# Two attention heads on the two halves of the TensorE array, with the gate, the mask and the row minimum rearranged

## The chip, the cores and the metric

One core of a Trainium2 chip runs the kernel. The metric is the device time in microseconds; lower is better. The median of three runs before is 1534.74 us (1532.22 to 1535.27).

## The reference, cut to what matters

The model has two layers and works on 512 prompt tokens and 64 sample tokens at once. Each layer has 12 mixer heads of 64 columns, 4 heads that read 256 memory tokens, an output projection, and a gated FFN. Layer 0 uses attention with a forget gate, layer 1 stick-breaking attention:

```python
def fox_block(q, k, v, cq, ck, qpos, kpos):          # layer 0
    s = einsum('bqhd,bkhd->bhqk', q, k) * SCALE
    s = s + cq[..., :, None] - ck[..., None, :]      # cumulated log forget gates
    p = softmax(where(kpos <= qpos, s, -inf))
    return einsum('bhqk,bkhd->bqhd', p, v)

def sb_block(q, k, v, qpos, kpos):                   # layer 1
    z = einsum('bqhd,bkhd->bhqk', q, k) * SCALE
    mask = kpos < qpos
    u = where(mask, log_sigmoid(-z), 0.0)
    rest = cumsum(u, axis=3, reverse=True) - u
    a = where(mask, exp(log_sigmoid(z) + rest), 0.0)
    return einsum('bhqk,bkhd->bqhd', a, v)
```

Prompt queries see prompt keys; the 64 sample queries see 512 cached keys and their own 64. Memory heads have a plain softmax over 256 keys. Everything is float32.

## The kernel before, in words

Activations lie feature-major: 128 features on the partitions, 576 tokens (64 sample, 512 prompt) along the free axis. A projection is a "tile" of 128 output features: 8 steps over the features, each with three products (high times high, high times low, low times high, `passes`, L690) for two halves of the tokens. The weights of a tile are a slab: SP loads it into `w_raw` (`slab`, L431), ScalarE makes `w_hi` (`high`, L994), GpSimd makes `w_lo` (`low`, L565).

Attention runs in calls, each for two heads: two memory calls and then six pair calls in each layer (`calls`). The order of the work is written out by hand, per engine; the engines meet at semaphores. A call has nine units: `u` 0 to 3 are the four 128-query blocks of head 0, 4 to 7 those of head 1, and 8 holds the sample queries of both heads. A block i sees (i+1) x 128 keys. In each unit TensorE

1. does some pieces of fill (`fill`): a piece is one of the 8 steps of a projection tile, six products, and the three tiles of a pair call are q, k and v of the next pair; `spread` says how many pieces each unit has;
2. transposes the probabilities of the unit before (`turn`, L774), after `probs_ready`;
3. makes the scores of the unit two later (`scores`, L760) into one of two banks, `score[:, u % 2]`, after `score_free` says that the unit two before it has been read.

Value products (`values`, L802) run once per head: head 0's in unit 5 of its call, head 1's in unit 0 of the next, the sample's (`values_sample`, L813) in unit 1 of the next. Both heads' queries lie in `qz[par]`, 128 rows with the other head's half zero, so a score product uses all 128 rows of the array; a value product uses all 128 columns, of which 64 are the head's, and the evictions `out_high` and `out_low` take those 64 rows.

Between the score product and the transpose a unit goes through ScalarE and VectorE:

- layer 0 (`front`): VectorE adds the gates (L1386, per-query scalar `cq` and a row `ckb` of keys), adds the causal mask to the diagonal block (L1392), frees the bank, takes the row minimum (L1395); ScalarE's exponential (L1086) with its row sum; VectorE's reciprocal and scaling (`normalize`, L1402);
- layer 1: ScalarE's softplus (three operations, L1073, L1076, L1078); VectorE's front: an add (L1361), a reverse scan (L1364), a subtraction (L1368), after which the bank is free; ScalarE's exponential (L1084). The mask is a bfloat16 product onto the score bank (L766);
- memory calls: VectorE copies the scores (L1377), frees the bank and takes the minimum, and the rest is as in layer 0.

ScalarE also copies each transposed unit out of PSUM (`copy_turned`, L1092). Its order in unit u is: softplus of unit u+1, exponential of u, copy of u-1, then `high` of the next slab in units where a tile starts.

SP's queue (`cache`, L442 on) loads a pair's cached keys `kb`, cached values `vcs` and, in layer 0, the gate rows `gates` and `ckbs`, all after the whole output of the call two before.

Of the kernel before, what the change touches and what calls it, by code (L numbers as in the profile page):

```python
# [99 lines left out]
def build(nc, x_t, mem_t, w_mkv, w_in, w_f, w_out, w_gu, w_dn, gains, b_f, ck, cv, clf, cmk, cmv,  # L100
# [4 lines left out]
    def sb(name, shape, dt=F32, stack=ctx):  # L105
# [19 lines left out]
    mask_b = sb("mask_b", [P, P + DEC], BF16)  # L125
# [4 lines left out]
    cq = sb("cq", [P, QT, HEADS])  # L130
    cq_s = sb("cq_s", [P, PAIRS])
# [3 lines left out]
    qz = [at(f"qz{i}", [P, 2, TOK]) for i in range(2)]  # L135
# [8 lines left out]
    pt = at("pt", [P, QT, SEQ])  # L144
# [4 lines left out]
    ckbs = [at(f"ckbs{i}", [P, KEYS_S]) for i in range(2)]  # L149
    cum = at("cum", [HEADS, PAST + TOK])  # L150
# [4 lines left out]
    dup = sb("dup", [HEADS, P], F32, region)  # L155
# [21 lines left out]
    spare = [tile[:, 0:SLAB] for tile in (qz[0][:, :, :].rearrange("p h c -> p (h c)"),  # L177
                                          qz[1][:, :, :].rearrange("p h c -> p (h c)"), kb[0], kb[1],
                                          vcs[:, :, :, :].rearrange("p i j c -> p (i j c)"),
                                          vs[:, :, :, :].rearrange("p i j c -> p (i j c)"))]  # L180
    mvt = pt[:, :, 0:N_MEM]
    m_sum = sumsq[:, 0:N_MEM]
    m_sq = pt[:, :, :].rearrange("p j (a c) -> p (j a) c", a=2)
# [110 lines left out]
    class Call:  # L294
# [5 lines left out]
        def __init__(self, layer, half, par, mem=False, tiles=(), spread=(0,) * UNITS, fill=0):  # L300
# [8 lines left out]
            start = 2 * DEPTH + 1 + layer * LAYER_ROUNDS  # L309
            self.round = a * MEM_ROUNDS + start if mem else \  # L310
                a * PAIR_ROUNDS + (start + MEM_PAIRS * (MEM_ROUNDS - PAIR_ROUNDS))
            self.out = (a + layer * ATTNS) * 3
# [45 lines left out]
    def calls(eng, layer, call):  # L358
# [16 lines left out]
        with eng.Fori(0, (PAIRS - 2) // 2) as i:  # L375
# [46 lines left out]
    def _(sp):  # L422
# [10 lines left out]
        def cache(layer, half, par, mem):  # L433

            c = Call(layer, half, par, mem)
            at_least(sp, out_ready, 0 if layer == 0 and mem else c.out - 3)
            if mem:
# [5 lines left out]
                .then_inc(cache_in[par], 16)  # L443
            sp.dma_start(vc[par][:, :, :], cv[layer, bass.ds(c.pair, 1)].rearrange("a p (j c) -> (a p) j c", j=QT)) \
                .then_inc(cache_in[par], 16)
            if layer == 0:
# [4 lines left out]
                for hd in range(2):  # L451
# [4 lines left out]
                                 row[:, 0:KEYS_S].to_broadcast([HD, KEYS_S])).then_inc(cum_in[par], 16)  # L456

# [15 lines left out]
        for layer in range(DEPTH):  # L473
# [13 lines left out]
            for t in range(2, 8):  # L487
                slab(s0 + t, t % 2, w_in[layer, t])
                if t in (5, 6):
                    cache(layer, 1, t - 5, False)  # L490
            with sp.Fori(0, (PAIRS - 2) // 2) as i:
                for par in range(2):
                    for c in range(3):
# [3 lines left out]
                        if c == 1:  # L497
                            cache(layer, i + 2, par, False)
# [61 lines left out]
    def _(pool):  # L560
# [16 lines left out]
        def zero_rows(layer):  # L577
# [3 lines left out]
            for par in range(2):  # L581
                tiles += [qz[par][HD:P, 0, :], qz[par][0:HD, 1, :], qs[par][HD:P, 0:DEC], qs[par][0:HD, DEC:]]
# [99 lines left out]
    def _(pe):  # L682
# [58 lines left out]
        def scores(c, u):  # L741

            if u == 0:
                pe.wait_ge(qkv_ready, c.qk)
            sample = u == 2 * QT
            hd, i = divmod(u, QT)
            if sample:
                pe.wait_ge(cache_in[c.par], c.caches)
                query = qs[c.par][:, :]
                if not c.mem:  # L750
                    pe.wait_ge(out_free, c.out + 1)
                keys, own = kb[c.par], 0
            else:
                query = qz[c.par][:, hd, DEC + i * P:DEC + (i + 1) * P]
                keys, own = (mk[:, c.layer, c.par, :], 0) if c.mem else (kb[c.par], KEYS_S)
            pe.wait_ge(score_free, c.use + (u - 1))
            parts = c.parts(u)
            for n, (out, cols) in enumerate(parts):
                masked = c.stick and n == len(parts) - 1
                mm = pe.matmul(out, query, keys[:, own + cols.start:own + cols.stop],  # L760
                               start=True, stop=not masked)
            if c.stick:

                mask = mask_b[:, P:] if sample else mask_b[:, 0:P]
                out, width = parts[-1][0], mask.shape[-1]
# [953 lines left out]
```

## Time and profile before

| | |
|---|---|
| median of 3 runs | 1534.74 us |
| the profiled execution | 1533.26 us |
| its span | 1531.5 us |
| TensorE busy | 1446.4 us, 94% |
| VectorE busy | 987.9 us, 65% |
| ScalarE busy | 645.4 us, 42% |
| GpSimd busy | 539.0 us, 35% |
| attention, layer 0 | 66 to 312 us |
| attention, layer 1 | 794 to 1055 us |

The span is the time from the first to the last instruction in one profiled execution; the device time has 1.8 us more around it. Matmul ends are modelled, so products that are shown to overlap follow one another at the distance of their starts.

### The profile page before, as it was taken

The page shows a single profiled execution, that of the slowest core. Times are in us where ns is not written, and L with a number is a line of the kernel's source. Part 1 is how long each engine was busy: PE and PEld are TensorE (multiplying, and loading weights), DVE is VectorE, ACT ScalarE, POOL GpSimd, SP SyncE. Part 2 cuts the span into 40 slices and gives each one's busy share as a digit, 9 for nine tenths or more (in the row PEclk, how much of TensorE's full clock was granted, in tenths as well). Part 3 has the DMA queues.
Part 4 walks back from the last instruction along what each step waited for, and adds up shares of the span by engine and source line. Part 5 has one row for each costly group of instructions (what it writes and reads, how often), then busy time and mean ns, then how long its engine had stood idle before and what let it go on. Part 6 is the DMA issues. An engine that isn't in the chain of part 4 may idle for free.

```text
span 1531.5 us, 26749 instructions
## 1 busy us (share of the span) xinstructions
PE 1446.4 (94%) x10199; PEld 1362.1 (89%) x10199; DVE 987.9 (65%) x1457; ACT 645.4 (42%) x1198; POOL 539.0 (35%) x299
## 2 busy tenths in 40 slices
PE   5899999899999999999899999988999999999996
PEld 5788888799989999999888888877999899999995
DVE  7678777723575558455977666664256755765577
ACT  5454444443342334233535776674423323322343
POOL 1512122134442344234641211111533433533444
PEclk9999999999999999999999999999999999999998
DMA  6223333122322232223220222210222223222212
GB/s 255 71 61 109 125 121 101 48 68 84 103 71 67 81 118 69 70 82 110 63 76 29 86 83 86 84 59 28 94 74 94 70 83 108 78 72 81 102 55 90
DMA packets 49430, 130.55 MB, mean 85 GB/s; under 512 B 5533, under 2 KB 11677, under 8 KB 49217
## 3 DMA queue, kind: packets, MB, share of 16 engines
q1 hardware_dynamic: 44688, 121.23, 24.1%
q10 hardware_dynamic: 4656, 8.21, 1.4%
q8 instruction: 51, 0.84, 0.2%
q14 instruction: 35, 0.28, 0.1%
HBM read 118.85 MB, written 10.57 MB: 85 GB/s over the span
## 4 chain that ended last, share of the span: by engine, by line
PE 72%; DVE 16%; ACT 5%; issue 2%; DMA 1%; DVEq 1%; ACTq 1%; SPq 0%; POOL 0%; POOLq 0%
PE acc L690 54%; DVE d_lo L1567 5%; PE score L958 5%; PE out_ps L802 4%; PE score L760 3%; PE turned L774 2%; DVE x L1576 2%; DVE work_c L1364 2%; PE out_ps L958 1%; ACT w_hi L994 1%; DVE f_lo L1559 1%; DMA w_raw<-in_w_in 1%; PE out_ps L813 1%; DVE work_a L1368 1%; DVE work_a L1361 1%
## 5 line engine op out<-in xcount | busy, mean ns | idle before, releaser
L565 POOL TENSOR_TENSOR w_lo<-w_raw,w_hi 128x1024 fp32r<-128x1024 f32 x142 | 348.6, 2455 | 699.5 <-ACT w_hi L994 699.2
L690 PE MATMUL acc<-xg_hi,w_hi 128*128 128x288 f32 x2048 | 463.6, 308 | 0.8 <-POOL w_lo L565 0.8
L690 PE MATMUL acc<-xg_hi,w_lo 128*128 128x288 f32 x2048 | 438.4, 296 | 0.0
L690 PE MATMUL acc<-xg_lo,w_hi 128*128 128x288 f32 x2048 | 437.8, 295 | 0.0
L690 PEld LDWEIGHTS acc<-xg_hi,w_hi 128*128 128x128 f32 x2048 | 332.2, 189 | 20.9 <-issue 13.5
L690 PEld LDWEIGHTS acc<-xg_hi,w_lo 128*128 128x128 f32 x2048 | 329.6, 189 | 0.0
L690 PEld LDWEIGHTS acc<-xg_lo,w_hi 128*128 128x128 f32 x2048 | 329.2, 188 | 0.0
L994 ACT ACTIVATE w_hi<-w_raw 128x1024 fp32r<-128x1024 f32 x146 | 154.8, 1060 | 375.9 <-PE acc L690 358.4
L958 PE MATMUL score<-f_hi,d_hi 128*128 128x288 f32 x352 | 106.3, 302 | 22.6 <-DVE x L1576 22.3
L1522 DVE TENSOR_TENSOR work_b<-work_b,rstd 128x576 f32<-128x576 f32 x44 | 86.2, 1960 | 39.2 <-ACT work_b L1203 39.2
L958 PE MATMUL score<-f_lo,d_hi 128*128 128x288 f32 x352 | 103.9, 295 | 0.0
L958 PE MATMUL score<-f_hi,d_lo 128*128 128x288 f32 x352 | 103.7, 295 | 0.0
L1092 ACT ACTIVATE pt<-turned 128x256 f32<-128x256 f32 (+3 forms) x128 | 53.7, 419 | 110.7 <-PE turned L774 110.5
L574 POOL TENSOR_TENSOR sumsq<-sumsq,work_c 128x576 f32<-128x576 f32 x34 | 53.6, 1575 | 130.3 <-ACT work_c L1018 129.9
L1548 DVE TENSOR_TENSOR f_lo<-f_new,f_hi 128x576 fp32r<-128x576 f32 (+1 forms) x38 | 73.3, 1929 | 40.2 <-ACT f_hi L1214 40.2
L1567 DVE TENSOR_TENSOR d_lo<-d_sum,d_hi 128x512 fp32r<-128x512 f32 (+1 forms) x96 | 94.0, 984 | 5.5 <-ACT d_hi L1236 4.1
L958 PEld LDWEIGHTS score<-f_hi,d_hi 128*128 128x128 f32 x352 | 66.0, 188 | 29.6 <-DVE d_lo L1567 27.1
L1236 ACT ACTIVATE d_hi<-d_sum 128x512 fp32r<-128x512 f32 (+1 forms) x96 | 56.3, 593 | 70.2 <-PE score L958 46.7
L774 PE MATMUL turned<-cst,work_b 128*128 128x128 f32 x372 | 68.4, 279 | 15.1 <-DVE work_b L1402 10.4
L1536 DVE TENSOR_TENSOR f_new<-acc,work_b 128x576 f32<-128x576 f32 x38 | 28.8, 758 | 82.8 <-PE acc L690 82.8
L1335 DVE TENSOR_TENSOR work_a<-acc,rstd 128x576 f32<-128x576 f32 x44 | 33.2, 755 | 75.4 <-PE acc L690 62.0
L760 PE MATMUL score<-kb,qz 128*128 128x128 f32 (+1 forms) x192 | 69.6, 445 | 9.8 <-DVEq L1370 9.8
(180 smaller groups left out, 2536.1 us busy)
## 6 DMA issues: line engine op xcount, KB each, us to landing
w_raw<-in_w_gu SPq DMA_DIRECT2D x88, 512.0 KB, 3.2
w_raw<-in_w_in SPq DMA_DIRECT2D x40, 512.0 KB, 5.7
w_raw<-in_w_out SPq DMA_DIRECT2D x16, 512.0 KB, 3.3
d_raw<-in_w_dn SPq DMA_DIRECT2D x16, 512.0 KB, 3.8
d_raw<-in_w_dn SPq DMA_DIRECT2D x32, 256.0 KB, 2.7
out_k_o<-kb ACTq DMA_DIRECT2D x12, 288.0 KB, 5.1
out_v_o<-vf_z ACTq DMA_DIRECT2D x12, 288.0 KB, 6.7
kb<-in_ck SPq DMA_DIRECT2D x12, 256.0 KB, 2.7
```

Of the source, the lines that this page charges most:

```text
L565: pool.tensor_tensor(w_lo[par][:, 0:cols], raw(s, par, cols), w_hi[par][:, 0:cols].bitcast(F32), ALU.subtract).then_inc(wlo_made, 1)
L690: mm = pe.matmul(acc[:, tpar, h, 0:c1 - c0], w[par][:, k * P:(k + 1) * P], a[:, c0:c1], start=first and n == 0, stop=last and n == 2)
L760: mm = pe.matmul(out, query, keys[:, own + cols.start:own + cols.stop], start=True, stop=not masked)
L774: mm = pe.transpose(turned[:, j * P:(j + 1) * P], tile[:, j * P:(j + 1) * P], ident)
L802: mm = pe.matmul(out_ps[:, c0:SEQ], val, pt[:, j, c0:SEQ], start=(j == 0), stop=(j == count - 1), skip_group_check=True)
L958: mm = pe.matmul(bank, w, a[:, f, k, :], start=(k == 0 and q == 0 and r in (0, 1, 3)), stop=(k == kts - 1 and q == 2), skip_group_check=True)
L994: act.activation(w_hi[par][:, 0:cols], raw(s, par, cols), ACT.Copy).then_inc(whi_made, 1)
L1092: act.activation(out, src, ACT.Copy).then_inc(turned_free, 1)
L1236: act.activation(d_hi[:, n % RING, 0:cols], d_weight(pair, r)[:, 0:cols], ACT.Copy) \
L1522: dve.tensor_tensor(work_b[:, 0, :], work_b[:, 0, :], rstd[:, :], ALU.mult)
L1548: dve.tensor_tensor(f_lo[:, own, i, :], src, f_hi[:, own, i, :].bitcast(F32), ALU.subtract) .then_inc(flo_made, 1)
L1567: dve.tensor_tensor(d_lo[:, n % RING, 0:cols], d_weight(pair, r)[:, 0:cols], d_hi[:, n % RING, 0:cols].bitcast(F32), ALU.subtract).then_in ...
```

## The change

- Queries of a pair lie in one tile `qb[:, par]`, head 0 on partitions 0 to 63 and head 1 on 64 to 127. Units interleave the heads: unit 2i is head 0 of block i, unit 2i+1 head 1. `scores(c, i)` makes both, each on 64 rows of the array, after both banks are free. It stands in units 0, 2, 4 for the next block, in unit 7 for the first block of the next call; the sample's scores stand in unit 6.
- `values` makes both heads in one go in unit 0 of the next call, each on 64 columns of the array and into its own 64 rows of `out_ps`; probabilities need two tiles `pt`. The eviction is one instruction of 128 rows, and comes one unit later (ScalarE) and two later (VectorE); the sample's value product moves from unit 1 to unit 3, its evictions to units 4 and 5.
- In layer 0 the mask is a TensorE product, as in layer 1. The query's gate is dropped, being constant along a row of a softmax; so are the transposes that made it. VectorE adds the key's gate and takes the row minimum in one instruction.
- In memory calls VectorE takes the minimum from PSUM, ScalarE's exponential reads PSUM, and the bank is free after that.
- A pair's `kb` and gate loads stand behind the third slab of the call, not the second; `vcs` comes after them and after the sample's value product two calls before.
- `spread` of a pair call changes from (2, 2, 4, 3, 3, 2, 3, 3, 2) to (1, 3, 3, 3, 2, 3, 2, 3, 4), and the loops over pairs are written out in the program.

```diff
-            return N_MEM if self.mem else (u % QT + 1) * P
+            return N_MEM if self.mem else (u // 2 + 1) * P
...
-                        (2, 2, 4, 3, 3, 2, 3, 3, 2), fill)
+                        (1, 3, 3, 3, 2, 3, 2, 3, 4), fill)
...
-            at_least(sp, out_ready, 0 if layer == 0 and mem else c.out - 3)
+            at_least(sp, out_ready, 0 if layer == 0 and mem else c.out - (2 if mem else 3))
...
-            sp.dma_start(vc[par][:, :, :], cv[layer, bass.ds(c.pair, 1)].rearrange("a p (j c) -> (a p) j c", j=QT)) \
-                .then_inc(cache_in[par], 16)
             if layer == 0:
...
+            sp.wait_ge(out_ready, c.out - 2)
+            sp.dma_start(vc[par][:, :, :], cv[layer, bass.ds(c.pair, 1)].rearrange("a p (j c) -> (a p) j c", j=QT)) \
+                .then_inc(cache_in[par], 16)
...
-                        if c == 1:
+                        if c == 2:
                             cache(layer, i + 2, par, False)
...
+        def scores(c, i):
+
+            if i == 0:
                 pe.wait_ge(qkv_ready, c.qk)
+            pe.wait_ge(score_free, c.use + 2 * i)
+            keys, own = (mk[:, c.layer, c.par, :], 0) if c.mem else (kb[c.par], KEYS_S)
+            cols = slice(DEC + i * P, DEC + (i + 1) * P)
+            outs = [score[:, c.buf(2 * i + hd), 0:c.width(2 * i)] for hd in range(2)]
+            for hd in range(2):
+                rows = slice(hd * HD, (hd + 1) * HD)
+                mm = pe.matmul(outs[hd], q[c.par][rows, cols], keys[rows, own:own + c.width(2 * i)],
+                               start=True, stop=c.mem)
+                if c.mem:
+                    mm.then_inc(score_ready, 1)
+            if not c.mem:
+                for hd in range(2):
+                    mask_on(c, 2 * i + hd, outs[hd]).then_inc(score_ready, 1)
...
+        def values(c):
+
+            pe.wait_ge(turned_free, c.turned_round(2 * QT - 1) + 1)
+            if not c.mem:
                 pe.wait_ge(score_free, c.used(2 * QT))
+            at_least(pe, out_free, c.out)
             count = MB if c.mem else QT
             for j in range(count):
                 c0 = 0 if c.mem else j * P
+                for hd in range(2):
+                    rows, cols = slice(hd * HD, (hd + 1) * HD), slice(j * P + hd * HD, j * P + (hd + 1) * HD)
+                    val = mv[:, c.layer, c.par, cols] if c.mem else v[c.par][:, j, rows]
+                    mm = pe.matmul(out_ps[rows, c0:SEQ], val, pt[hd][:, j, c0:SEQ], start=(j == 0),
+                                   stop=(j == count - 1), skip_group_check=True)
             mm.then_inc(out_ready, 1)
...
                     turn(prev, 2 * QT)
-                    values(prev, 1)
+                    values(prev)
                     turn_rest(prev)
...
-                if u == 1 and prev is not None:
+                if u == 3 and prev is not None:
                     values_sample(prev)
-                if u == QT + 1:
-                    values(c, 0)
                 fill(half)
                 if u:
                     turn(c, u - 1)
-                if u + 2 < UNITS:
-                    scores(c, u + 2)
-                elif nxt is not None:
-                    scores(nxt, u + 2 - UNITS)
+                if u in (0, 2, 4):
+                    scores(c, u // 2 + 1)
+                elif u == 6:
+                    scores_sample(c)
+                elif u == 7 and nxt is not None:
+                    scores(nxt, 0)
...
+                src = score[:, b, 0:w] if c.mem else work_a[:, b, 0:w]
+                act.activation(work_b[:, b, 0:w], src, ACT.Exp, bias=least[:, b:b + 1],
                                scale=-1.0, accum_out=total[:, b:b + 1]).then_inc(exp_out, 1)
+                if c.mem:
+                    act.drain()
+                    act.sem_inc(score_free, 1)
...
+            for n, (z, cols) in enumerate(c.parts(u)):
+                if n:
+                    dve.drain()
+                last = dve.tensor_tensor_reduce(work_a[:, b, cols], z, gate_k[:, cols], 1.0, lowest if n else 3e38,
+                                                ALU.add, ALU.min, lowest)
+            last.then_inc(exp_in, 1)
```

## Rows read from the trace of the kernel before

**Rows 1.** Windows: us, busy of PE, PEld, DVE, ACT, POOL, granted clock, DMA.

```profile
66.00:108.00 42.00, 37.67 (x233) 32.04 (x232) 33.41 (x85) 20.01 (x60) 7.11 (x3) 1.00 0.21 59
108.00:312.00 204.00, 198.22 (x1269) 171.32 (x1267) 154.09 (x338) 89.89 (x228) 38.38 (x16) 0.99 0.29 95
794.00:850.00 56.00, 51.79 (x325) 44.04 (x324) 42.24 (x103) 31.97 (x89) 9.51 (x4) 1.00 0.21 67
850.00:1010.00 160.00, 152.36 (x1001) 130.58 (x999) 107.68 (x171) 110.31 (x243) 31.07 (x13) 1.00 0.21 71
...
1030.00:1035.00 5.00, 4.14 (x16) 3.27 (x16) 2.87 (x7) 3.01 (x7) 0.00 (x0) 0.66 0.18 68
```

**Rows 2.** Chain of waits, layer 1, 860 to 930: start us, us, what.

```profile
862.69 1.05 ACT w_hi L994
864.40 0.69 ACT work_c L1076
...
865.94 0.69 DVE work_a L1361
...
868.27 0.69 DVE work_a L1368
869.20 0.70 PE score L760 x2
```

**Rows 3.** Timeline of TensorE, layer 1: start us, us, instruction, [idle before <- releaser].

```profile
890.59 0.91 PE L760 MATMUL score<-kb,qz 128*128 128x384 f32 x2 [1.32 <-DVEq L1370]
...
895.31 1.02 PE L760 MATMUL score<-kb,qz 128*128 128x512 f32 x2
896.17 0.22 PE L766 MATMUL score<-mask_b,ident_b 128*128 128x128 bf16 x1
...
896.54 0.42 PE L690 MATMUL acc<-xg_lo,w_hi 128*128 128x288 f32 x2
896.81 0.42 PE L690 MATMUL acc<-xg_hi,w_lo 128*128 128x288 f32 x2
...
905.80 0.70 PE L760 MATMUL score<-kb,qz 128*128 128x256 f32 x2 [0.56 <-DVEq L1370]
...
907.24 0.60 PE L774 MATMUL turned<-cst,work_b 128*128 128x128 f32 x4
907.67 2.32 PE L802 MATMUL out_ps<-pt,vs 128*128 128x512 f32 x8
909.83 0.27 PE L774 MATMUL turned<-cst,work_b 128*128 128x128 f32 x1
...
927.21 0.91 PE L760 MATMUL score<-kb,qz 128*128 128x384 f32 x2 [1.33 <-DVEq L1370]
```

**Rows 4.** Timelines of ScalarE and VectorE, layer 1, two units.

```profile
891.60 0.49 ACT L1073 ACTIVATE work_c<-score 128x384 f32<-128x384 f32 x1 [0.28 <-PE score L766]
...
896.42 0.60 ACT L1073 ACTIVATE work_c<-score 128x512 f32<-128x512 f32 x1
...
893.30 0.56 DVE L1361 SCALAR_TENSOR_TENSOR work_a<-score,work_c 128x384 f32<-128x384 f32 x1 [0.83 <-ACT work_c L1078]
...
894.96 0.56 DVE L1368 TENSOR_TENSOR work_a<-score,work_c 128x384 f32<-128x384 f32 x1
...
898.45 0.69 DVE L1361 SCALAR_TENSOR_TENSOR work_a<-score,work_c 128x512 f32<-128x512 f32 x1 [0.64 <-ACT work_c L1078]
...
900.53 0.69 DVE L1368 TENSOR_TENSOR work_a<-score,work_c 128x512 f32<-128x512 f32 x1
```

**Rows 5.** Groups by shape, VectorE 66 to 312, ScalarE 66 to 108: busy, mean ns.

```profile
L1392 DVE TENSOR_TENSOR work_a<-work_a,cst 128x128 f32<-128x128 f32 x48 | 25.1, 523 | 3.6
...
L1086 ACT ACTIVATE work_b<-work_a,least 128x256 f32<-128x256 f32 x17 | 8.5, 503 | 3.3 <-DVE least L1395 3.3
L1092 ACT ACTIVATE pt<-turned 128x256 f32<-128x256 f32 x14 | 5.4, 383 | 13.9 <-PE turned L774 13.8
```

**Rows 6.** Page, DMA issues: KB each, us to landing.

```profile
w_raw<-in_w_in SPq DMA_DIRECT2D x40, 512.0 KB, 5.7
```

More of the change, by code:

```diff
@@ L143, in build @@
     vf = vf_z[:, DEC:]
-    pt = at("pt", [P, QT, SEQ])
+    pt = [at(f"pt{i}", [P, QT, SEQ]) for i in range(2)]
     pts = at("pts", [P, QT * P + P])
@@ L374, in calls @@
         call(pair0, mem1, pair(1, 1, 8))
-        with eng.Fori(0, (PAIRS - 2) // 2) as i:
+        for i in range((PAIRS - 2) // 2):
             odd, even = pair(i + 1, 1, 8, i), pair(i + 2, 0, 11, i)
@@ L488, in _ @@
                 slab(s0 + t, t % 2, w_in[layer, t])
-                if t in (5, 6):
-                    cache(layer, 1, t - 5, False)
-            with sp.Fori(0, (PAIRS - 2) // 2) as i:
+                if t in (5, 7):
+                    cache(layer, 1, t // 7, False)
+            for i in range((PAIRS - 2) // 2):
                 for par in range(2):
@@ L739, in _ @@
                 turn_mem(s - 1)
-        def scores(c, u):
-            if u == 0:
-                pe.wait_ge(qkv_ready, c.qk)
[L745 to L757, printed above, removed]
-            for n, (out, cols) in enumerate(parts):
[L759 to L765, printed above, removed]
-                mm = pe.matmul(out[:, out.shape[-1] - width:], ident_b[:, :], mask, start=False, stop=True)
@@ new lines, in mask_on @@
+        def mask_on(c, u, out):
+            mask = mask_b[:, int(c.stick), P:] if u == 2 * QT else mask_b[:, int(c.stick), 0:P]
+            width = mask.shape[-1]
+            return pe.matmul(out[:, out.shape[-1] - width:], ident_b[:, :], mask, start=False, stop=True)
+        def scores(c, i):
+            if i == 0:
+                pe.wait_ge(qkv_ready, c.qk)
+            pe.wait_ge(score_free, c.use + 2 * i)
[11 more added lines that the diff above has]
+                    mask_on(c, 2 * i + hd, outs[hd]).then_inc(score_ready, 1)
@@ new lines, in scores_sample @@
+        def scores_sample(c):
+            pe.wait_ge(cache_in[c.par], c.caches)
+            if not c.mem:
+                pe.wait_ge(out_free, c.out)
+            pe.wait_ge(score_free, c.use + (2 * QT - 1))
+            parts = c.parts(2 * QT)
+            for n, (out, cols) in enumerate(parts):
+                mm = pe.matmul(out, qs[c.par][:, :], kb[c.par][:, cols],
+                               start=True, stop=c.mem or n < len(parts) - 1)
+            if not c.mem:
+                mm = mask_on(c, 2 * QT, parts[-1][0])
@@ L789, in turn_rest @@
                             work_b[:, c.buf(2 * QT), KEYS_S - P:KEYS_S], 1)
-        def values(c, hd):
-            pe.wait_ge(turned_free, c.turned_round(QT * (hd + 1) - 1) + 1)
-            if hd and not c.mem:
+        def values(c):
+            pe.wait_ge(turned_free, c.turned_round(2 * QT - 1) + 1)
+            if not c.mem:
                 pe.wait_ge(score_free, c.used(2 * QT))
-            at_least(pe, out_free, c.out + hd)
+            at_least(pe, out_free, c.out)
             count = MB if c.mem else QT
@@ L800, in values @@
                 c0 = 0 if c.mem else j * P
-                val = mv[:, c.layer, c.par, j * P:(j + 1) * P] if c.mem else v[c.par][:, j, :]
-                mm = pe.matmul(out_ps[:, c0:SEQ], val, pt[:, j, c0:SEQ], start=(j == 0),
-                               stop=(j == count - 1), skip_group_check=True)
+                for hd in range(2):
[3 more added lines that the diff above has]
+                                   stop=(j == count - 1), skip_group_check=True)
             mm.then_inc(out_ready, 1)
@@ L1176, in _ @@
             if layer == 0:
-                act.wait_ge(turned_ready, 2 * DEPTH + 1)
-                act.activation(cq[:, :, :], turned[:, 0:QT * HEADS].rearrange("p (i h) -> p i h", i=QT),
-                               ACT.Copy)
-                for hd in range(2):
-                    rows = slice(hd * HD, (hd + 1) * HD)
-                    last = act.activation(cq_s[rows, :],
-                                          turned[rows, QT * HEADS + hd:(QT + 1) * HEADS:2], ACT.Copy)
-                last.then_inc(turned_free, 1)
                 act.wait_ge(mem_stored, 16 * MKV_SLABS)
```

143 lines of the change are left out of this document (60 added, 83 removed).

## Prediction

> **What bounds the kernel now.** I read the stage windows first. Attention is 66 to 312 us (layer 0) and 794 to 1055 us (layer 1), a third of the span, and the change touches nothing else that costs time. In layer 0 the nine-unit calls of the six head pairs keep TensorE busy for 198.2 of 204 us with VectorE at 154 and ScalarE at 90: TensorE's columns set the pace there. In layer 1 the same pairs leave more idle (152.4 of 160 us busy) although VectorE (108) and ScalarE (110) are far from full [rows 1]. So I read the chain of waits there: it does not stay on TensorE: it goes from ScalarE's `w_hi` copy and softplus over VectorE's front to a score product [rows 2]. The timeline of TensorE shows the same from its side: two waits in each call, 0.56 and 1.33 us, both of a score product for `score_free` [rows 3]. Layer 1 is half a column problem and half a latency problem: two score banks, and each product waits until the unit two before it has been read.
>
> **The change, part by part.** All prices come from the profiled execution: 1533.3 us, of which the span is 1531.5; the median of the runs, 1534.7, lies 1.5 above it.
>
> *Heads on array halves.* One head's 512-column score product takes 0.86 us (895.31 to the mask at 896.17), so the 1280 columns of a head's four take 2.15; the four value products of a head take 2.16 (907.67 to 909.83) [rows 3]. A pair call has two of each, 8.62 us. No row shows a half-array product. If the two heads ran side by side throughout, 4.31 us would go; if one after the other, nothing. Each of these products is two instructions (a single head's product is listed as x2), and both of head 0's use the same half. I therefore let only the second of head 0 run beside the first of head 1: three parts of four for the scores, and, as the values alternate heads four times, nine of sixteen there. That saves 4.30/4 + 4.32 x 7/16 = 3.0 us a call, 36 over 12 calls. A memory call has 2 x 4 x 0.43 us of each, and saves 0.86 + 1.50 = 2.36, four times 9.4. The page TensorE: Matmul & The Clock Gate of the Trainium skill, Part 3, says that products on different row or column groups run concurrently, within a few ns of one another; no row here shows it, and by it the whole 4.31 us would go, the case "fully side by side" below.
>
> *Mask on TensorE in layer 0.* A mask product costs 0.37 - 0.27 = 0.10 us of spacing (896.17 to 896.54, less the ordinary distance to 896.81) [rows 3]. Nine a call, six calls: +5.4 us. In layer 1 they are there already.
>
> *Gate add and row minimum in one.* VectorE loses the 523 ns diagonal add and either the reduction or nothing of it: the new instruction costs no less than the add that it replaces, and no more than that and the reduction together. At either end VectorE ends up with less to do, and it has 50 us free in layer 0's pairs [rows 1, 5]; only if it came to set the pace would the end matter. The single query write, the single 128-row eviction, four memsets on GpSimd and the gates' transposes go too, and the loops over pairs are written out, which spares the queues register work. All of this stands beside TensorE's products. About 2 of the 5.8 us idle in layer 0's pairs may close; I count -2.
>
> *Cache loads later.* SP issues `kb` and the gate rows one slab later, then holds for the previous pair's sample output (now at unit 3) before `vcs`. Behind that hold stands the weight slab after next. It lands 5.7 us after issue [rows 6]; from unit 3 to the `w_hi` copy at unit 6 TensorE has some 8 us of products, so it costs nothing with 2 us to spare, and ScalarE, with every copy behind it, would stand still for what exceeds them.
>
> *Interleaved heads: the wait that grows.* Before, a score product for unit u+2 waits for the front of unit u, with another unit in flight. After, `scores(c, i)` writes both banks, and so waits until both units of the pair before are read. The second of them is late: its softplus stands on ScalarE behind `copy_turned` of a unit that TensorE transposes only at the end of the iteration before. Where two iterations of fill covered that work, one does now, and behind the waiting score product stands all further fill. In layer 1 this is worked out for each of the four places, with 0.80 us for a piece of fill (six products, two in 0.27), 0.11 for a transpose (four in 0.43, 907.24 to 907.67) [rows 3] and 0.2 for hand-overs (an estimate):
> - Unit 4 (`scores` 3): copy 0.38, `w_hi` 1.05, softplus of 384 columns 1.70 (891.60 to 893.30), front 2.22 (893.30 to 895.52) [rows 2, 4, 5], hand-overs 0.2: 5.55. TensorE meanwhile has two pieces and two transposes, 1.8. Wait 3.7.
> - Unit 7 (`scores` of the next call): it needs the front of the sample unit. Copy 0.5, `w_hi` 1.05, softplus 2.3 (an estimate: 0.8 for the first operation, then 864.40 to 865.94), front 3.26 (865.94 to 869.20) [rows 2, 4], 0.2: 7.3. TensorE has the sample's scores, three pieces and four transposes, 3.9. Wait 3.4.
> - Unit 2: two copies 0.55, softplus and front of 256 columns 1.37 + 1.67 (estimated from the step between 384 and 512 columns [rows 4]), 0.2: 3.8 against 2.5. Wait 1.3.
> - Unit 6: softplus 2.03 and front 2.77 of 512 columns [rows 4], an eviction 0.45, 0.2: 5.45 against 4.65. Wait 0.8.
>
> Together 9.2 us a call where 1.9 stood: +7.3, six calls +44. (The last call has less fill; I take it as the others.) In layer 0 the front is one instruction and needs no softplus, so these waits stay covered.
>
> *Memory calls.* `score_free` now comes from ScalarE, after its exponential reads PSUM, and that stands behind a copy that waits for the transposes just before the next scores. A wait is copy 0.38 + exponential 0.50 [rows 5] + 0.5 for reading its accumulator and the hand-overs (an estimate) = 1.4; three in each of the two calls, one of them with `w_hi` and an eviction, 2.9: 9.9 us a layer against the 4.3 and 4.2 idle now in 66 to 108 and 794 to 850 [rows 1]. Twice +5.6 = +11.2.
>
> *Clock.* In the last pair's call, with TensorE busy 4.1 of 5 us, the granted clock was 0.66 over 1030 to 1035, where it stayed at 1.00 over 850 to 1010 [rows 1]: 2.4 GHz for part of it and 1.2 for the rest, 1.7 us of columns lost. By the waits above TensorE will be busy for a smaller share still. I take one such dip in each call of layer 1 and hide half of it in the waits: +5.
>
> **Sum.** Layer 0 pairs -18 + 5.4 - 2 = -14.6. Layer 1 pairs +44 - 18 + 5 = +31. Memory calls +11.2 - 9.4 = +1.8. Together +18.2: 1551.5 for the profiled execution, 1553 for the median.
>
> **Rivals.**
> - *Fully side by side.* 1.3 us more in each pair call and 1.08 in each memory call: 16 + 4 = 20 less, 1533, no change. For it: the halves share no rows of the array. Against it: both instructions of one product need the same half.
> - *Every change of array shape empties the pipeline.* Two products starting 0.27 apart are shown as 0.42 long [rows 3], so an end lies about 0.16 us behind the next start; a pair call and a memory call change shape ten times each: 1.6 x 16 = 26 more, 1579. The page TensorEngine Tiling (Array Packing), section Key Properties, of the Trainium skill says that a change of tiling mode drains TensorE. It speaks against the change; no row of the kernel before has such a change to show it. If the halves did not overlap at all, 45 more: 1598.
> - *Faster: layer 1's waits stay short.* The place is the softplus behind the copy at units 4 and 7. If ScalarE gets there earlier than I lay it, because TensorE's own delay also delays its fill and the `w_hi` copy falls into the wait, the added wait may be half, 3.65 a call: 22 less, and the dips 5 less, 1526. It decides below 4.3 us added per call (7.3 - 18.2/6). For it: ScalarE is busy only 110 of 160 us there.
>
> **How the numbers follow.** Chances: the sum as worked out 0.55 (1538 to 1572); halves that don't overlap or a drain 0.13; fully side by side 0.12; short waits 0.20. Two in ten left out, the range is 1518 to 1592: its low end is short waits with part of the full overlap, its high end the drain with some of the lost overlap. About 0.2% (3 us) is what a measurement of this kernel can tell from no change. Faster 0.22 (most of the short waits, some of the full overlap), same 0.07, slower 0.71.
>
> **What would show it.** In layer 1, four waits of a score product in each pair call, the longest at units 4 and 7, and a call of about 42 us where 36.6 lie between 890.59 and 927.21 now [rows 3]; in layer 0, a call of some 31.6 instead of 34 (204/6) and still hardly an idle TensorE. Two half-array products starting together, with the next behind one duration rather than two, would show overlap. I am wrong if layer 1's pairs are not longer than before, or if layer 0's gain less than 2 us a call.

## The result and the profile after

The changed kernel takes 1579.8 us (median of four runs, 1576.1 to 1591.5) where the kernel before takes 1534.0: a ratio of 1.0312, 95% interval 1.0254 to 1.0371. It is slower, as forecast, and inside the range, but by 46 us where 18 were forecast. The profiled execution has a span of 1574.9 us, 43.4 more than before.

Windows of the kernel after, columns as in [rows 1]:

```profile
66.00:108.00 42.00, 32.42 (x191) 25.82 (x192) 17.55 (x57) 16.02 (x49) 7.08 (x3) 0.88 0.19 59
108.00:312.00 204.00, 198.52 (x1434) 167.67 (x1434) 106.56 (x289) 92.79 (x237) 41.86 (x18) 1.00 0.30 99
862.00:1040.00 178.00, 141.73 (x918) 118.21 (x918) 87.22 (x148) 97.17 (x221) 28.61 (x12) 0.90 0.18 61
1055.00:1098.00 43.00, 29.70 (x172) 22.36 (x166) 18.12 (x29) 21.75 (x50) 2.34 (x1) 0.80 0.07 26
900.00:904.00 4.00, 4.00 (x21) 2.70 (x18) 0.27 (x1) 2.23 (x4) 0.00 (x0) 0.68 0.11 44
916.00:920.00 4.00, 4.00 (x21) 4.00 (x20) 1.01 (x3) 0.96 (x3) 0.00 (x0) 0.57 0.00 0
```

The third line holds the four steady calls of layer 1: 178 us, where before 160 us held more than four calls, and the granted clock is 0.90 where it was 1.00 [rows 1]. The fourth is the end of the last call, at 0.80. The last two lines look closer: TensorE is busy throughout, and is granted well under full speed, right behind two waits. Those are in its timeline, columns as in [rows 3]:

```profile
899.30 2.08 PE L757 MATMUL score<-kb,qb 64*128 64x512 f32 x4 [3.57 <-DVEq L1370]
...
907.34 1.10 PE L773 MATMUL score<-kb,qs 128*128 128x512 f32 x2 [0.52 <-DVE o_lo L1411]
...
914.73 0.49 PE L757 MATMUL score<-kb,qb 64*128 64x128 f32 x4 [3.19 <-DVEq L1370]
...
917.00 0.68 PE L690 MATMUL acc<-xg_hi,w_lo 128*128 128x288 f32 x2
917.48 0.68 PE L690 MATMUL acc<-xg_hi,w_hi 128*128 128x288 f32 x2
...
933.00 0.92 PE L757 MATMUL score<-kb,qb 64*128 64x384 f32 x4 [1.65 <-DVEq L1370]
...
943.27 1.89 PE L757 MATMUL score<-kb,qb 64*128 64x512 f32 x4 [3.56 <-DVEq L1370]
...
950.97 1.10 PE L773 MATMUL score<-kb,qs 128*128 128x512 f32 x2
```

The waits stand where the prediction laid them: unit 7 (914.73, 3.19), unit 2 (933.00, 1.65), unit 4 (943.27, 3.56). From 917.00 on, the fill's products, listed two to a line, start 0.48 us apart, where two take 0.27 at full speed [rows 3]. Each of the two long waits is followed by such a stretch.

The chain of waits shows what the wait at unit 4 is made of:

```profile
937.68 0.23 PE turned L784 x2
...
938.05 1.22 ACTq L1076
939.27 0.38 ACT work_c L1075
...
940.31 0.53 ACT work_c L1080
...
941.57 0.96 DVE work_c L1364
...
942.61 0.56 DVE work_a L1368
943.17 0.06 DVEq L1370
943.27 1.89 PE score L757 x4
```

It runs from a transpose over ScalarE's queue (held 1.22 us behind the copy and `w_hi`), the softplus of the second head and VectorE's front to the score pair: the list of the prediction, item by item.

Where the 43.4 us came from, by the starts of the sample's scores (one per call) in both timelines; a layer's last call is taken to the projection's product that waits for its `o_lo`:

| stretch | forecast | measured |
|---|---|---|
| layer 0, six pair calls | -14.6 | -15.5 (a steady call 33.8 to 31.44) |
| memory calls, both layers | +1.8 | +4.2 |
| layer 1, first pair call | +5.2 | +9.2 (29.85 to 39.06) |
| layer 1, four steady calls | 4 x 5.2 | +31.1 (36.68 to 44.45 each) |
| layer 1, last call and its tail | +5.2 | +12.4 |
| everything else | 0 | +2.0 |

Layer 1's pair calls are 52.7 us longer, against 31. That is most of the miss, 22 of 25 us of the span, and the experiments are mostly about it. The row of the memory calls begins, for layer 1, only at the sample's scores of the first of them. From the first score product on, layer 1's two take 41.55 us (781.40 to 822.95) where they took 39.09 (793.27 to 832.36). That is 1.3 more than the table shows, from "everything else"; the memory calls cost some 5.5 us where 1.8 were forecast.

### The profile page after: what moved, and what is told of

The parts are those of the page before. It is cut to its first block, busy times and chain, and to the rows that moved or that the text cites. A ratio compares the mean times of both kernels' runs of the same rounds, so it can differ in the third digit from the quotient of the medians.

```text
span 1574.9 us, 25743 instructions
## 1 busy us (share of the span) xinstructions
PE 1435.0 (91%) x10248; PEld 1338.2 (85%) x10248; DVE 892.9 (57%) x1339; ACT 629.8 (40%) x1179; POOL 534.7 (34%) x291
## 4 chain that ended last, share of the span: by engine, by line
PE 76%; DVE 13%; ACT 6%; issue 2%; ACTq 2%; DVEq 1%; POOL 0%; DMA 0%; SPq 0%; POOLq 0%
PE acc L690 56%; PE score L959 5%; DVE d_lo L1557 5%; PE score L757 3%; PE turned L784 3%; PE out_ps L813 2%; DVE x L1566 2%; PE out_ps L959 2%; DVE work_c L1364 1%; ACT w_hi L995 1%; DVE f_lo L1549 1%; ACT work_c L1078 1%; ACTq L1076 1%; ACT work_c L1080 1%; PE out_ps L824 1%
## 5 line engine op out<-in xcount | busy, mean ns | idle before, releaser
L690 PE MATMUL acc<-xg_lo,w_hi 128*128 128x288 f32 x2048 | 444.1, 299 | 0.0
L690 PE MATMUL acc<-xg_hi,w_lo 128*128 128x288 f32 x2048 | 443.8, 299 | 0.0
L690 PEld LDWEIGHTS acc<-xg_lo,w_hi 128*128 128x128 f32 x2048 | 335.7, 192 | 0.0
L690 PEld LDWEIGHTS acc<-xg_hi,w_lo 128*128 128x128 f32 x2048 | 335.3, 192 | 0.0
L757 PE MATMUL score<-kb,qb 64*128 64x128 f32 (+3 forms) x192 | 44.6, 543 | 55.3 <-DVEq L1370 53.2
L1361 DVE SCALAR_TENSOR_TENSOR work_a<-score,work_c 128x512 f32<-128x512 f32 (+3 forms) x54 | 27.7, 514 | 109.0 <-ACT work_c L1080 108.8
```

The costliest lines, as they stand in the source:

```text
L690: mm = pe.matmul(acc[:, tpar, h, 0:c1 - c0], w[par][:, k * P:(k + 1) * P], a[:, c0:c1], start=first and n == 0, stop=last and n == 2)
L757: mm = pe.matmul(outs[hd], q[c.par][rows, cols], keys[rows, own:own + c.width(2 * i)], start=True, stop=c.mem)
```

## Experiments

Times are medians; the ratio is to the kernel before, run on the same chip. "The combination" is a kernel of the third group.

**Layer 1: waits or clock?**

```diff
+                if c.stick and u in (4, 7) and (u == 4 or nxt is not None):
+                    slot = c.tiles[(done[0] - 1) // c.per][0] % 2
+                    for _ in range(34 if u == 4 else 32):
+                        pe.matmul(acc[:, slot, 0, HALF:512], ident_b[:, :],
+                                  mask_b[:, :, :].rearrange("p a c -> p (a c)")[:, 0:512 - HALF], start=False, ...)
                 if u in (0, 2, 4):
                     scores(c, u // 2 + 1)
```

> The kernel after, with 34 extra half-width bf16 products ahead of the scores that wait at unit 4 and 32 ahead of those at unit 7, in the stick-breaking layer alone; they go to a part of a bank that nobody reads. They fill time in which TensorE stood waiting for VectorE and change nothing else. Theory (the clock): the two waits of 3.2 to 3.6 us of each call let the granted clock fall behind them; without the standstill the granted clock of the steady stick-breaking calls rises from 0.90 to 0.98 or more, and the kernel gets 12 to 20 us faster, though each call waits for VectorE as long as before. Rival (the waits alone are the whole loss, and the columns behind them do not pay): within 5 us of the kernel after, or slower by what the extra products take.

Measured: 1565.2 us, ratio 1.0199 (1.0179 to 1.0218), 15 us faster than the kernel after. Work that nobody needs made the kernel faster. The clock rose to 0.98, not to 1.00, and the last call hardly moved (41.8 us for 42.1). So the fill was extended to that call:

```diff
-                if c.stick and u in (4, 7) and (u == 4 or nxt is not None):
+                if c.stick and (... or u in (2, 6) and nxt is None) and done[0] % c.per:
-                    for _ in range(34 if u == 4 else 32):
+                    for _ in range({2: 30, 4: 34, 6: 16, 7: 32}[u]):
```

> The run with extra products ahead of the scores at units 4 and 7, and in the last stick-breaking call also ahead of those at units 2 (30 products) and 6 (16); nothing else changes. The last call kept 41.8 us when units 4 and 7 alone were filled. Theory (its loss is the clock's: the wait at unit 2 is open, and it has little fill of its own): the granted clock of that call rises above 0.95, the call and its tail get 3 to 6 us shorter, the kernel 1559 to 1562. Rival (its loss is standing time: with 7 pieces of fill in place of 24, each wait there is longer than in the other calls): the clock rises, the call stays within 2 us, the kernel at 1563 to 1567.

Measured: 1559.9 us, ratio 1.0170 (1.0151 to 1.0190). Windows (the steady calls, the last call) and timeline of this run:

```profile
863.00:1028.00 165.00, 152.67 (x1180) 132.29 (x1180) 87.54 (x151) 97.86 (x222) 29.45 (x12) 1.00 0.20 66
1028.00:1083.00 55.00, 46.61 (x355) 38.52 (x356) 27.52 (x46) 30.18 (x69) 4.92 (x2) 0.97 0.09 31
```

```profile
987.19 1.10 PE L773 MATMUL score<-kb,qs 128*128 128x512 f32 x2 [0.84 <-DVE o_lo L1417]
...
991.22 3.23 PE L875 MATMUL acc<-mask_b,ident_b 128*128 128x224 bf16 x32
994.38 0.49 PE L757 MATMUL score<-kb,qb 64*128 64x128 f32 x4
...
1017.68 3.42 PE L875 MATMUL acc<-mask_b,ident_b 128*128 128x224 bf16 x34
1021.41 1.13 PE L757 MATMUL score<-kb,qb 64*128 64x512 f32 x4 [0.31 <-DVEq L1376]
...
1028.29 1.10 PE L773 MATMUL score<-kb,qs 128*128 128x512 f32 x2 [0.84 <-DVE o_lo L1417]
```

The extra products fill the old waits almost exactly (3.16 and 3.73 us to the score pair's start, where 3.19 and 3.56 stood), and a steady call takes 41.10 us at a granted clock of 1.00. The difference to 44.45, 3.35 us a call, is the clock. The last call and its tail became 3.3 us shorter than with the first fill, inside the range of the theory; of its 12.4 us, 8.8 stay. They are standing time: over the last call and its tail (1039.82 to 1098.10) TensorE is idle for 17.7 us in the kernel after, where it was for 8.1 in the kernel before (1008.93 to 1054.82). In this run one dip fell in a memory call that the profiled execution of the kernel after took at full clock (27.8 us for 24.95), so the fill's gain is if anything understated.

```diff
-                if c.stick and u + 1 < UNITS:
-                    softplus(c, u + 1)
+                if c.stick and u % 2:
+                    for n in range(u + 1, min(u + 3, UNITS)):
+                        softplus(c, n)
```

> The kernel after, with ScalarE issuing the two softplus of a block of scores one behind the other, at the odd units, instead of one per unit; so the two score banks come free about a unit earlier. Theory (the waits come from the second bank of a pair being read one unit late): the wait at unit 4 falls from 3.6 to about 0.9 us, the one at unit 2 from 1.7 to nothing, the one at unit 7 from 3.3 to 2.5 or 3; 4 to 5 us for each of six calls, and 1 more for a dip of the clock, so 25 to 35 us faster than the kernel after. Rival (the loss sits in the half-height products themselves, when TensorE changes between half and whole array): unchanged within 5 us.

Measured: 1563.6 us, ratio 1.0188 (1.0166 to 1.0211): 16 us faster than the kernel after, not 25 to 35. The wait at unit 2 went, but unit 4 kept 3.54 us and unit 7 3.09, and a new wait of 1.35 us stands before a transpose; a steady call is only 1.2 us shorter (43.26 us). The chain of waits at unit 4, and the timelines of VectorE and GpSimd beside it:

```profile
934.04 1.05 ACT w_hi L995
935.09 0.42 ACT work_b L1086
935.51 0.56 DVE work_a L1363
...
936.15 2.18 DVE work_c L1366
...
939.07 1.22 PE score L757
```

```profile
932.35 0.96 DVE L1366 TENSOR_TENSOR_SCAN work_c<-work_a 128x384 f32<-128x384 f32 x1
...
935.17 2.35 POOL L565 TENSOR_TENSOR w_lo<-w_raw,w_hi 128x1024 fp32r<-128x1024 f32 x1 [10.49 <-ACT w_hi L995]
935.51 0.56 DVE L1363 SCALAR_TENSOR_TENSOR work_a<-score,work_c 128x384 f32<-128x384 f32 x1 [0.20 <-ACT work_b L1086]
936.15 2.18 DVE L1366 TENSOR_TENSOR_SCAN work_c<-work_a 128x384 f32<-128x384 f32 x1
```

The second front now waits, not for its softplus, but for the exponential of the unit two before, whose `work_a` it overwrites, and that exponential stands behind `w_hi`. VectorE loses only 0.20 us by it. The larger part is the reverse scan, which takes 2.18 us where the first head's took 0.96: it starts while GpSimd's `w_lo` runs (935.17 to 937.52) and ends 0.81 us after it, and so it is in all four steady calls. In the kernel after the scans of this width meet at most the last 0.14 us of `w_lo` and take 0.96. No run moves `w_lo` alone. A stall that loses its cause went to the next thing that was late. So neither theory's number fits.

```diff
+                elif u > 6 and nxt is not None and nxt.stick:
+                    scores_one(nxt, u - 7)
+                elif c.stick and u < 6:
+                    scores_one(c, u + 2)
```

(`scores_one` issues one head's half-height product and its mask, waiting for one bank as the kernel before does.)

> The kernel after, with the stick-breaking layer's training scores issued one head per unit, two units ahead, as in the kernel before; heads stay interleaved on the two halves, and the value products, masks and everything of the first layer stay as in the kernel after. Theory (the pair order makes the waits, the waits make the clock fall): the long waits at units 2, 4 and 7 shrink to those of the kernel before (about 1.9 us per call), the granted clock of the layer goes back above 0.97, a call takes 35 to 36 us instead of 44.4, and the kernel takes 1518 to 1530 us, faster than both. Rival (half-height products drain or slow TensorE by themselves): a call stays above 40 us and the kernel above 1560.

Measured: 1522.4 us, ratio 0.9932 (0.9915 to 0.9948), faster than both kernels. In this run's windows and timeline TensorE has hardly any idle time left in the steady calls of layer 1 (0.63 of 140 us), and a call takes 34.98 us:

```profile
850.00:990.00 140.00, 139.37 (x918) 111.70 (x917) 87.25 (x148) 98.20 (x221) 28.67 (x12) 1.00 0.23 78
```

```profile
920.02 1.02 PE L784 MATMUL score<-kb,qs 128*128 128x512 f32 x2
...
955.00 1.02 PE L784 MATMUL score<-kb,qs 128*128 128x512 f32 x2
```

The pair order makes the waits and the waits lower the clock; the half-array products as such do not make layer 1 slower than before. The same edit in the last call alone:

```diff
+                elif c.stick and nxt is None and u < 6:
+                    scores_one(c, u + 2)
```

> The kernel after, with the training scores of the last stick-breaking call alone (all but its first pair) issued one head per unit, two units ahead. The forecast priced that call like the five before it; it came out 12.4 us above the kernel before, with its tail, where the others came out 7.7 above. Theory (with no next call, nothing fills the pair waits of the last one, and the clock falls to 0.8 there): the last call and its tail take 7 to 11 us less, and the calls before it stay as they were, so 7 to 11 us faster than the kernel after. Rival (the last call is long because its value products and transposes have nothing beside them, whatever the order of the scores): within 3 us of the kernel after.

Measured: 1577.7 us, ratio 1.0288 (1.0262 to 1.0314). The call took 39.2 us for 42.1, 2.9 less, and the total is 2 us lower, less than the kernel's scatter: the rival's number, and the theory's falls. But the rival's reason does not hold either. The last call still begins with a pair, after a wait of 3.64 us, and runs at a clock of 0.83 to 0.87; with no pair anywhere in layer 1 (the run before) it took 33.0, so the order of the scores does matter there.

**How much the halves overlap**

```diff
-            for j in range(count):
-                for hd in range(2):
+            for hd in range(2):
+                for j in range(count):
```

> The kernel after, with the 64-column value products of a unit issued first for all blocks of one head and then for all of the other, instead of alternating between the two column halves of the array. Theory (alternating products run side by side): sixteen products go from 2.30 to about 4.3 us, as before; about 6 us more for each of twelve training calls where TensorE is the bound, less what falls into waits: 25 to 50 us slower than the kernel after. Rival (each half is a queue of its own, and order does not matter, or the overlap comes from elsewhere): within 3 us.

Measured: 1603.7 us, ratio 1.0455 (1.0437 to 1.0472), 24 us slower than the kernel after, just under the range of the theory. In the timelines of the combination, which has the order of the kernel after, and of this run, the sixteen products take 2.31 us (168.71 to 171.02) and 3.86 (211.00 to 214.86):

```profile
168.71 2.37 PE L824 MATMUL out_ps<-pt,vs 128*64 128x512 f32 x16
171.02 0.33 PE L795 MATMUL turned<-cst,work_b 128*128 128x128 f32 x1
171.28 0.70 PE L757 MATMUL score<-kb,qb 64*128 64x256 f32 x4
171.91 0.28 PE L745 MATMUL score<-mask_b,ident_b 128*128 128x128 bf16 x2
```

```profile
211.00 3.93 PE L813 MATMUL out_ps<-pt,vs 128*64 128x512 f32 x16
214.86 0.33 PE L784 MATMUL turned<-cst,work_b 128*128 128x128 f32 x1
```

Alternating heads run side by side, and almost fully: one head's four, over all 128 columns, took 2.16 alone [rows 3]. One after the other, both heads took 3.86, not the 4.3 expected; why is open.

The next run is the combination with `scores_one` for the first layer too:

```diff
-                elif c.stick and u < 6:
+                elif not c.mem and u < 6:
                     scores_one(c, u + 2)
```

> The combination (stick-breaking scores one head per unit, memory banks freed by VectorE's copy) with the first layer's training scores also one head per unit. It tells apart two readings of a half-height pair. The forecast's (the second instruction of one head beside the first of the other, three parts of four, and no other cost): a call of the first layer gets 1.07 us longer, 31.4 to 32.5, and the kernel 5 to 7 us slower than the combination. Rival (the two heads run fully side by side, and every excursion from whole to half height costs some 0.2 us, which a pair pays once and two single products twice): 2.15 us of columns plus four excursions more, 2.9 us, a call of 34.3, and the kernel 14 to 17 us slower.

Measured: 1522.4 us, ratio 0.9933 (0.9915 to 0.9951), 17.6 us slower than the combination, a call 34.83 us for 31.44. The rival is right, its numbers a little low. The timeline of this run shows the 256-column product of a single head:

```profile
178.02 0.70 PE L773 MATMUL score<-kb,qb 64*128 64x256 f32 x2
178.65 0.23 PE L745 MATMUL score<-mask_b,ident_b 128*128 128x128 bf16 x1
```

One head takes 0.63 us, and two heads take 0.63 us (171.28 to 171.91 above): the second is free. But the columns of one are only 0.43 (half of the 0.86 for 512 [rows 3]), so 0.2 us is paid for going to half height. For 128, 384 and 512 columns a pair takes 0.42, 0.85 and 1.06 where TensorE runs at full clock, as in layer 0: always half the two heads' columns and 0.2 more.

> The combination with 16 extra bf16 products of 32 columns in each training call of the first layer, alone between full-height pieces of fill, and using 64 of the array's 128 rows; their results go to columns of a bank that nobody reads. Theory (a change between half and whole height costs TensorE about 0.2 us there and back): a call gets 16 x 0.2 = 3.2 us longer than with the same products at full height (the run after this), and the kernel 18 us slower than that run. Rival (half height costs nothing by itself): the two runs are within 3 us.

> As the run before, with the 16 extra products of a call using all 128 rows. Both theories: 0.03 to 0.07 us each, as a mask product (0.05) costs, so a call 0.5 to 1.1 us longer and the kernel 3 to 7 us slower than the combination.

```diff
+                pe.matmul(acc[:, slot, 0, HALF:HALF + 32], ident_b[0:64, :], mask_b[0:64, 0, 0:32], ...)
```

Measured: 1524.5 us with 64 rows, ratio 0.9946 (0.9928 to 0.9964), 1511.6 with 128, ratio 0.9855 (0.9837 to 0.9874); a call 35.37 and 32.74 us. 2.63 us over 16 products is 0.16 us for one excursion to half height, somewhat under the expected 0.2, and the 128-row product itself costs 0.08 (32.74 - 31.44, over 16), a little over the expected 0.03 to 0.07.

**The memory calls**

```diff
             if c.mem:
-                dve.tensor_reduce(lowest, score[:, b, 0:w], AX, ALU.min).then_inc(exp_in, 1)
+                dve.tensor_copy(wide, score[:, b, 0:w])
+                dve.drain()
+                dve.sem_inc(score_free, 1)
+                dve.tensor_reduce(lowest, wide, AX, ALU.min).then_inc(exp_in, 1)
```

> The kernel after, with the score bank of a memory call freed as before the change: VectorE copies the scores to SBUF, frees the bank and takes the minimum from the copy, and the exponential reads the copy. Theory (the memory calls lose what the forecast put at 11.2 us to banks that come free after ScalarE's exponential): the six waits of 1 to 3 us in each layer's memory calls go, VectorE has 36 copies more; 2 to 6 us faster than the kernel after in all, as half of the waits is taken up by the value products that came side by side. Rival (those waits only move what the next wait would take): within 2 us.

Measured: 1560.7 us, ratio 1.0175 (1.0160 to 1.0189), 19 us faster than the kernel after, three times the upper end expected. In layer 0 the score waits of the kernel after, such as these, go but for one of 1.6 us, and the first pair call comes 8.5 us earlier:

```profile
70.03 1.23 PE L757 MATMUL score<-mk,qb 64*128 64x256 f32 x4 [3.09 <-ACTq L1092]
...
105.38 0.70 PE L757 MATMUL score<-mk,qb 64*128 64x256 f32 x4 [2.51 <-ACTq L1092]
```

The window of this run that answers to 66 to 108:

```profile
61.00:103.00 42.00, 39.05 (x259) 32.49 (x257) 30.50 (x80) 19.79 (x57) 7.14 (x3) 0.96 0.20 62
```

Nothing took the waits' place, and the granted clock of that stretch went from 0.88 to 0.96. The gain reaches beyond the memory calls: the first pair call of layer 1 takes 34.85 us where the kernel after takes 39.06. Two waits at its start in the kernel after, and the one that is left in this run:

```profile
825.62 0.49 PE L757 MATMUL score<-kb,qb 64*128 64x128 f32 x4 [1.05 <-ACTq L1092]
...
833.34 0.70 PE L757 MATMUL score<-kb,qb 64*128 64x256 f32 x4 [3.07 <-DVEq L1370]
```

```profile
814.32 0.70 PE L757 MATMUL score<-kb,qb 64*128 64x256 f32 x4 [1.00 <-DVEq L1367]
```

Both edits, this one and `scores_one` for layer 1, make the combination.

> Both edits together: the stick-breaking scores one head per unit, and the memory calls' banks freed by VectorE's copy. Theory: the two losses are in different stretches, so the gains add: 1514 to 1520 us, 0.9 to 1.3 per cent below the kernel before. Rival (the memory calls' waits are absorbed): as with the scores one head per unit alone, 1522.

Measured: 1504.8 us, ratio 0.9810 (0.9797 to 0.9824). The gains add almost in full (75 us, where 57 and 19 were gained apart), below the expected 1514 to 1520, and this is the fastest version: 29 us below the kernel before, 75 below the kernel after.

**Two small prices**

```diff
-            for hd in range(2):
-                mask_on(c, 2 * i + hd, outs[hd]).then_inc(score_ready, 1)
+                mm.then_inc(score_ready, 1)
```

> The combination of the run before, without the 54 causal mask products (so future positions are not masked and the output is another). Theory (each mask costs TensorE about 0.10 us where TensorE sets the pace, as the forecast's sum has it, in both layers): 4 to 6 us faster than with them. Rival one (the mask is taken up beside the 64-row products or in waits): within 1.5 us. Rival two (it costs its own weight load and turns the array from half to whole height: 0.25 us or more each): 13 us or more.

The edit took out the eight masks of the training scores in all twelve calls, 96, and left the sample's; the expectation counted 54. Measured: 1501.3 us, ratio 0.9784 (0.9770 to 0.9798), 3.5 less than with the masks, or 0.04 each. A steady call of layer 0 got 0.25 us shorter, 0.03 a mask. That fits none of the three cases and lies between the theory's, 4 to 6 for 54, and the first rival's: a mask costs less than the 0.10 priced, though not nothing.

```diff
-                last = dve.tensor_tensor_reduce(work_a[:, b, cols], z, gate_k[:, cols], 1.0, lowest if n else 3e38,
-                                                ALU.add, ALU.min, lowest)
+                dve.tensor_tensor(work_a[:, b, cols], z, gate_k[:, cols], ALU.add)
...
+            dve.tensor_reduce(lowest, wide, AX, ALU.min).then_inc(exp_in, 1)
```

> The combination with the first layer's gate add and row minimum as two instructions of VectorE again, the bank freed after the add and the minimum taken from the copy in SBUF. Theory (VectorE has time to spare in the first layer, so the edit was rightly costed at nothing): VectorE some 25 to 30 us busier over the six calls, the call unchanged at 31.4 us, the kernel within 2 us of the combination. Rival (the front is on the way to the next scores): a call 0.3 us or more longer, 2 to 6 us in all.

Measured: 1506.3 us, ratio 0.9826 (0.9808 to 0.9843), 1.5 more than the combination. In 127 to 251 us VectorE is busy for 80.5 us instead of 68.6, and the call stays 31.44: the edit costs nothing, as the theory said, though VectorE pays less for two instructions than expected, some 18 us over six calls (an estimate: 11.9 us in the 3.9 calls of that window).

## Why the prediction was right and wrong

- **The waits: right.** Forecast 9.2 us a call at four places; the profile after shows 8.9, at units 4 (3.56), 7 (3.19), 2 (1.65) and, smaller, in front of the sample's scores (0.52 in one of the two calls shown, none in the other).
- **The clock: the step that failed.** The prediction took "one such dip in each call of layer 1 and hide half of it in the waits: +5". The size of one dip was right, their number and the hiding were not. There are two, one behind each long wait, and nothing hides them: TensorE is busy throughout 900 to 904 and 916 to 920. The filled run prices them: 3.35 us for each steady call, 1.3 for the first, 3.6 for the last with its tail, together 18. That is 13 of the 22 us by which layer 1 was missed. Take the clock away and the forecast of a steady call, 41.85 less its 0.85 for the dip, is 41.0; the filled run has 41.10.
- **The last call and the first: mis-sized.** "I take it as the others" gave 5.2 for the last. With the clock mended 8.8 us remain, where 4.4 were priced without it: with 7 pieces of fill instead of 24 the wait at unit 2 is 3.30 us instead of 1.65, and more waits stand before transposes and the sample's scores. The first pair call has 3.5 more than priced too. That belongs to the memory calls before it: with their banks freed by VectorE's copy it takes 34.85 us, 5.0 more than before the change, where 5.2 were priced.
- **The overlap: right sum by luck.** Forecast 3.0 us a call, from three parts of four for scores and nine of sixteen for values. Measured are 1.3 for the scores (4.3 to 0.42 + 0.63 + 0.85 + 1.06) and 2.0 for the values (4.3 to 2.31). The heads run side by side, the scores fully, and each excursion to half height costs 0.16 to 0.2 us. Two rivals were both true, and together come near the number worked out from neither. TensorE: Matmul & The Clock Gate of the Trainium skill, Part 3, says that products on different row groups of the array run concurrently; the equal 0.63 us of one head and two agrees. TensorEngine Tiling (Array Packing) of the Trainium skill, section Key Properties, says that a change of tiling mode drains TensorE; the 0.2 us beside it agrees, though no run tells a drain from another cost of the change.
- **Layer 0: right**, 31.44 us a call against 31.6, 15.5 us gained against 14.6. The masks cost less than priced: 0.03 to 0.04 us instead of 0.10, so some 2 us for the 54 instead of 5.4. The 0.10 was misread: of the 0.37 us from the mask to the second line of fill, 0.34 is the distance of the first line of fill to the next, and that is as long behind a transpose, with no mask:

```profile
896.20 0.51 PE L690 MATMUL acc<-xg_hi,w_hi 128*128 128x288 f32 x2
...
909.86 0.50 PE L690 MATMUL acc<-xg_hi,w_hi 128*128 128x288 f32 x2
910.20 0.42 PE L690 MATMUL acc<-xg_lo,w_hi 128*128 128x288 f32 x2
```

- **Memory calls: right waits, small net, undervalued.** The waits were forecast at 9.9 us a layer, and layer 0 shows 10.6. The sum has no clock for them: in 66 to 108 it was granted 0.88, where it was 1.00 before, and the score pair behind the wait of 3.09 us is listed with 1.23 us, one at full clock with 0.70. So the net is some 5.5 us, not 1.8, and it hid that undoing one edit there is worth 19.
- **The cache loads and `spread`** were not tried apart. A call of 31.44 us with TensorE busy throughout leaves the loads nothing to cost in layer 0; whether another `spread` would shorten the waits of layer 1 is not shown.

The kernel after also scatters more than before, 15 us against 3. Its run of 1576.1 us had a mean granted clock of 0.974, its run of 1591.5 one of 0.961.

## What to carry to other kernels

Price a new wait on TensorE twice: the time it stands, and the stretch at a lower clock behind it, which here cost 1.7 us for each of a call's two long waits (3.2 and 3.6 us) and was not hidden by anything. When two heads share the array, a pair is worth it only if both buffers it fills come free without a wait: pairs where fill covers the wait (layer 0), single heads where a long chain frees the banks (layer 1). An edit that removes a copy may make an engine with a long queue the one that frees the bank; look who releases what before counting the copy as a gain.

## What was not expected of the hardware

- Two half-height float32 products on the two row halves cost what one costs (0.63 us for 256 columns, one head or two), plus 0.16 to 0.2 us for each change to half height and back, so a single one is dearer than its columns (0.63 us where 256 columns take 0.43).
- Alternating 64-column products of two heads took 2.31 us for sixteen, against 3.86 with the heads one after the other.
- Sixty-six unread products in each call made the kernel 15 us faster, as they kept the granted clock at 0.98 instead of 0.90.
- VectorE's reverse scan of 384 columns took 2.18 us, instead of 0.96, when it started while GpSimd made `w_lo`; in the kernel after, those of 256 columns that started so took 1.14 to 1.18 instead of 0.69.
